# Mixer of a hybrid decoder layer: masked scores one tile ahead, the norm's second half behind them, the state product ahead of half the projection, and the expert decode in 4-byte numbers

## The edit

On VectorE the masked scores become a function of their own, called for the tile ahead behind `norm_first` (the residual sum and the statistics), and `norm_second` (the rest of the norm) comes behind them; `norm_first` itself moves behind the state update and the scaling of y. On TensorE the transposes KB stand ahead of the levels, the waits are split up, and the state product HN is made ahead of the quarters 2 and 3 of the projection. On SyncE the load of x stands behind the loads of the levels of the next body instead of right behind the storing of h1. In the decode the 2-byte arrays, their casts and their transposed order are dropped.

```diff
@@ SyncE, body @@
+                    else:
+                        sp.wait_ge(h1_stored, 16 * t)
+                        load_x(t - 1)
...
                     if not first(t):
                         sp.wait_ge(h1_ready, t)
                         sp.dma_start(h1_dram[t - 1], x_in[:, :]).then_inc(h1_stored, 16)
-                        sp.wait_ge(h1_stored, 16 * t)
-                        load_x(t)
@@ TensorE, body @@
                     if not first(t):
                         pe.wait_ge(levels_ready, t)
-                        pe.wait_ge(read["OUT"], t)
-                        pe.wait_ge(read["YD"], t)
                         pe.wait_ge(read["HN"], t)
-                        levels(t, 0)
-                    levels(t, 1)
                     for h in range(GLA_BLOCKS):
                         pe.transpose(place["KB"][:, h * P:(h + 1) * P], k_end[:, h * P:(h + 1) * P], ident[:, :])
                     pe.transpose(place["KB"][:, 512:512 + P], xsb[:, KC, :], ident[:, :]).then_inc(made["KB"], 1)
+                    if not first(t):
+                        pe.wait_ge(read["OUT"], t)
+                        levels(t, 0)
+                        pe.wait_ge(read["YD"], t)
+                    levels(t, 1)
...
-                    if not first(t):
-                        project(t - 1, 2)
-                        project(t - 1, 3)
                     pe.wait_ge(read["SN"], t + 1)
                     for g in range(2):
                         last = pe.matmul(place["HN"][:, g * 512:(g + 1) * 512], kb_nat[:, 512:512 + P],
                                          xend[:, g * 512:(g + 1) * 512], start=True, stop=True)
                     last.then_inc(made["HN"], 1)
+                    if not first(t):
+                        project(t - 1, 2)
+                        project(t - 1, 3)
@@ VectorE, mixer @@
+                def scores_front(t, s):
                     dve.tensor_copy(scal[:, s, :, :], ...).then_inc(scal_ready, 1)
...
                     for h in range(GLA_BLOCKS):
                         dve.wait_ge(made[f"L{h}"], t + 1)
                         dve.tensor_tensor(masked[:, :], place[f"L{h}"][:, :], ...)
                         dve.tensor_reduce(att[:, h, :], ...).then_inc(att_ready, 1)
...
+                    if first(t):
+                        scores_front(t, s)
...
                     dve.tensor_tensor(y_sb[:, :], y_sb[:, :], gate_in[:, 1, :], ALU.mult).then_inc(y_gated, 1)
-                    if not first(t):
-                        norm_first(t)
                     dve.wait_ge(made["HN"], t + 1)
...
                     last.then_inc(yg_ready, 1)
+                    if not first(t):
+                        norm_first(t)
+                    if not final(t):
+                        scores_front(t + 1, 1 - s)
                     if not first(t):
                         norm_second(t)
@@ VectorE, decode @@
-                        dve.tensor_copy(place16[0], bidx[:, h0:h1, :].rearrange("p h k -> p k h"))
...
-                        for half, marks in enumerate((row_first, iota16)):
-                            dve.tensor_copy(marks16[half], marks.unsqueeze(2).to_broadcast([P, TOPK, G]))
+                        dve.tensor_copy(vals[:, h0:h1, 0:1], vidx_f[:, h0:h1, 0:1])
+                        dve.tensor_tensor(vals[:, h0:h1, 1:TOPK], vidx_f[:, h0:h1, 1:TOPK],
+                                          vidx_f[:, h0:h1, 0:TOPK - 1], ALU.subtract)
...
-                        w4 = where16[:, 0:size].rearrange("p (j k h) -> p j k h", j=TOPK, k=TOPK)
+                        w4 = where[:, 0:size].rearrange("p (h k j) -> p h k j", k=TOPK, j=TOPK)
+                        w3 = where[:, 0:size].rearrange("p (a j) -> p a j", j=TOPK)
...
-                            link(dve.tensor_reduce(ihalf[half][:, picks].rearrange("p (h k) -> p k h", h=G),
-                                                   w4.rearrange("p j k h -> p k h j"), AX, ALU.add), pick_step)
+                            link(dve.tensor_reduce(ihalf[half][:, picks], w3, AX, ALU.add), pick_step)
```

More of the change, by code:

```diff
@@ L783, in _ @@
                 load_gates(0)
-                load_x(0)
+                sp.sem_inc(h1_stored, 16)
                 sp.dma_start(ln[:, :, :], a["ln1"]).then_inc(ln_loaded, 16)
@@ L812, in body @@
                         sp.dma_start(h1_dram[t - 1], x_in[:, :]).then_inc(h1_stored, 16)
-                        sp.wait_ge(h1_stored, 16 * t)
-                        load_x(t)
                 tiles(sp, body)
+                sp.wait_ge(h1_stored, 16 * TILES)
+                load_x(TILES - 1)
                 sp.wait_ge(y_root, TILES)
@@ L827, in _ @@
                 sp.dma_start(h1_dram[TILES - 1], x_in[:, :]).then_inc(h1_stored, 16)
-                sp.wait_ge(h1_stored, 16 * TILES)
+                sp.wait_ge(h1_stored, 16 * TILES + 16)
                 for done in early_done:
@@ L1182, in norm_second @@
                     dve.tensor_tensor(x_in[:, :], x_in[:, :], ln[:, 1, :], ALU.add).then_inc(h1_ready, 1)
+                def scores_front(t, s):
+                    dve.tensor_copy(scal[:, s, :, :], scalars[:, bass.ds(t, 1), :, :].rearrange("p t k h -> p (t k) h")
+                                    ).then_inc(scal_ready, 1)
+                    dve.wait_ge(scal_ready, t + 1)
+                    for h in range(GLA_BLOCKS):
+                        dve.wait_ge(made[f"L{h}"], t + 1)
+                        dve.tensor_tensor(masked[:, :], place[f"L{h}"][:, :],
+                                          level_mask[:, :, :].rearrange("p l u -> p (l u)"),
+                                          ALU.mult).then_inc(read[f"L{h}"], 1)
+                        dve.wait_ge(read[f"L{h}"], t + 1)
+                        dve.tensor_reduce(att[:, h, :], masked[:, :].rearrange("p (l u) -> p u l", u=P),
+                                          AX, ALU.add).then_inc(att_ready, 1)
+                        dve.wait_ge(att_ready, GLA_BLOCKS * t + h + 1)
                 def body(t, s):
@@ L1198, in each @@
                         return scal[rows, s, kind, hs].unsqueeze(2).to_broadcast([n, hs.stop - hs.start, width])
-                    dve.tensor_copy(scal[:, s, :, :], scalars[:, bass.ds(t, 1), :, :].rearrange("p t k h -> p (t k) h")
-                                    ).then_inc(scal_ready, 1)
-                    dve.wait_ge(scal_ready, t + 1)
+                    if first(t):
+                        scores_front(t, s)
                     dve.wait_ge(read["X"], t + 1)
@@ L1207, in body @@
                     dve.tensor_tensor(heads(xend[:, :], 64), heads(xs[:, :], 64), each(4, 64), ALU.mult)
[L1209 to L1217, removed]
                     dve.tensor_tensor(heads(skip[:, :], 64), heads(xs[:, :], 64),
@@ L2279, in top_picks @@
                     some = list(enumerate(hs))[side * G // 2:(side + 1) * G // 2]
[L2281 to L2284, removed]
                     def raw(q):
@@ L2386, in top_picks @@
                              pick_step)
-                        link(dve.tensor_copy(place16[1], place_half[1][:, picks].rearrange("p (h k) -> p k h", h=G)), pick_step)
                     if 32 <= c < 38:
                         half = (c - 32) // 3
-                        w4 = where16[:, 0:size].rearrange("p (j k h) -> p j k h", j=TOPK, k=TOPK)
-                        shape = [P, TOPK, TOPK, G]
+                        w4 = where[:, 0:size].rearrange("p (h k j) -> p h k j", k=TOPK, j=TOPK)
+                        w3 = where[:, 0:size].rearrange("p (a j) -> p a j", j=TOPK)
+                        wide_shape = [P, G * TOPK, TOPK]
                         if c in (32, 35):
-                            link(dve.tensor_tensor(w4, place16[half].unsqueeze(1).to_broadcast(shape),
-                                                   marks16[half].unsqueeze(2).to_broadcast(shape),
+                            marks = (row_first, iota16)[half]
+                            link(dve.tensor_tensor(w3, place_half[half][:, picks].unsqueeze(2).to_broadcast(wide_shape),
+                                                   marks.unsqueeze(1).to_broadcast(wide_shape),
                                                    (ALU.is_ge, ALU.is_equal)[half]), pick_step)
                         if c in (33, 36):
-                            link(dve.tensor_tensor(w4, w4, names16[half].unsqueeze(2).to_broadcast(shape), ALU.mult), pick_step)
+                            names = (vals, vidx_f)[half][:, half * PHEADS + h0:half * PHEADS + h1, :]
+                            link(dve.tensor_tensor(w4, w4, names.unsqueeze(2).to_broadcast([P, G, TOPK, TOPK]),
+                                                   ALU.mult), pick_step)
                         if c in (34, 37):
-                            link(dve.tensor_reduce(ihalf[half][:, picks].rearrange("p (h k) -> p k h", h=G),
-                                                   w4.rearrange("p j k h -> p k h j"), AX, ALU.add), pick_step)
```

(1 more changed line is left out.)

## The program it belongs to

```python
def step(state, inp):                       # GLA, per chunk
    scores = jnp.einsum('bhtd,bhsd,bhtsd->bhts', qi, ki, decay)
    o = (jnp.einsum('bhts,bhse->bhte', scores, vi)
         + jnp.einsum('bhtd,bhde->bhte', qi * jnp.exp(b), state))
    ...
# SSD: y = y_diag + y_off + d_skip * xs, gated, RMS-normalized
mix = jnp.concatenate([o, y], axis=-1) @ w_out
h = layer_norm(ALPHA * h + mix, ln1_g, ln1_b)
h = layer_norm(ALPHA * h + memory_cross_attention(h, mem, ...), ln2_g, ln2_b)
# retrieval
s_top, i_top = lax.top_k(scores, 16)
cand = s_top[..., 0, :, None] + s_top[..., 1, None, :]
best, c_idx = lax.top_k(cand, 16)
i1 = jnp.take_along_axis(i_top[..., 0, :], c_idx // 16, axis=-1)
i2 = jnp.take_along_axis(i_top[..., 1, :], c_idx % 16, axis=-1)
expert = i1 * 128 + i2
out = sum over the 128 picks of gate * gelu(u[expert] . x) * v[expert]
```

## Where the time went without the edit

| what | us |
|---|---|
| median of 3 runs | 3667.46 (3661.23 to 3668.33) |
| the profiled execution, its own time | 3665.13 |
| its span in the profile | 3663.3 |
| busy in the span: TensorE / VectorE / ScalarE / GpSimd | 3020.9 / 2347.4 / 1042.0 / 1767.7 |
| mixer: one stretch of 69 us (833 to 902), TensorE / VectorE / ScalarE busy | 61.47 / 47.38 / 21.17 |
| the same stretch: mean granted TensorE clock | 0.93 |
| wait of VectorE for the projection, 8 times in all | 75.1 |
| mixer, tile from 902 us on: first masked product starts, last reduce ends | 910.05, 922.82 |

### One profiled run, no edit

One profiled execution on the slowest core, in us unless ns is written; L12 is line 12 of the kernel. 1 busy time (PEld: TensorE's weight loads), 2 busy tenths in 40 slices (PEclk: granted clock), 3 DMA queues, 4 the chain that ended last, 5 costly groups with the idle time before them and its releaser, 6 DMA issues.

```text
span 3663.3 us, 41284 instructions
## 1 busy us (share of the span) xinstructions
PE 3020.9 (82%) x14442; PEld 2044.2 (56%) x14442; DVE 2347.4 (64%) x5005; ACT 1042.0 (28%) x2819; POOL 1767.7 (48%) x1592
## 2 busy tenths in 40 slices
PE   8999988898999866666676634689999888999994
PEld 5878875656665533233233302467777666777771
DVE  3450037767612788898888878876566687666664
ACT  2320122422311323443343212222223222232222
POOL 2342200000000477777776766676565577655556
PEclk9999999999999988777877756789999956999996
DMA  3322242212314699999999999999999999999998
GB/s 126 121 92 92 98 170 83 61 50 67 102 75 197 240 394 409 404 399 404 410 402 379 409 409 356 361 394 409 409 409 409 408 337 342 409 410 409 409 409 336
DMA packets 311848, 1081.43 MB, mean 295 GB/s; under 512 B 33248, under 2 KB 56416, under 8 KB 309616
## 3 DMA queue, kind: packets, MB, share of 16 engines
q0 software_dynamic: 221184, 805.40, 56.3%
q1 hardware_dynamic: 90480, 273.68, 19.6%
HBM read 1042.78 MB, written 36.18 MB: 295 GB/s over the span
## 4 chain that ended last, share of the span: by engine, by line
DMA 25%; PE 15%; POOL 10%; DVE 10%; issue 6%; ACT 2%; POOLq 0%; DVEq 0%; ACTq 0%
DMA arena<-in_u_dram,idx 20%; DMA arena<-in_v_dram,idx_v 5%; POOL arena L1632 5%; POOL arena L1615 5%; PE small L1784 4%; DVE arena L2173 4%; PE acc L1667 4%; PE wide L1801 3%; PE small L1772 2%; DVE idx_v L2399 1%; DVE gates_v L2399 1%; PE acc L1865 1%; ACT gelu_v L1942 1%; DVE arena L2441 0%; PE small L1874 0%
## 5 line engine op out<-in xcount | busy, mean ns | idle before, releaser
L1615 POOL DMA_INDIRECT arena<-in_u_dram,idx x768 | 792.4, 1032 | 1188.4 <-DVE idx L2402 755.9
L1632 POOL DMA_INDIRECT arena<-in_v_dram,idx_v x752 | 812.4, 1080 | 385.3 <-issue 210.1
L1667 PE MATMUL acc<-arena 128*32 128x512 f32 x3008 | 494.6, 788 | 413.8 <-DMA arena<-in_v_dram,idx_v 392.1
L2173 DVE CUSTOM_DVE_ANT_0 arena<-arena,h 128x1024 f32<-128x1024 f32 x348 | 424.2, 1224 | 367.7 <-DMA arena<-in_u_dram,idx 366.9
L2173 DVE CUSTOM_DVE_ANT_0 arena<-arena,wide 128x1024 f32<-128x1024 f32 x420 | 508.3, 1217 | 139.7 <-DMA arena<-in_u_dram,idx 135.6
L1667 PEld LDWEIGHTS acc<-arena 128*32 128x32 f32 x3008 | 102.4, 130 | 671.6 <-issue 613.2
L1784 PE MATMUL small<-pwq 128*128 128x256 f32 x2048 | 465.7, 380 | 0.1
L1784 PEld LDWEIGHTS small<-pwq 128*128 128x128 f32 x2048 | 386.0, 190 | 81.3 <-issue 26.2
L1958 ACT ACTIVATE arena<-comb,w_v 128x32 f32<-128x32 f32 x768 | 199.0, 311 | 272.2 <-PE acc L1667 238.0
L412 PE MATMUL group<-w_nat_high,x_parts 128*128 128x512 f32 x768 | 239.4, 393 | 3.8 <-ACT arena L544 3.8
L2051 ACT ACTIVATE arena<-small 128x256 f32<-128x256 f32 x128 | 49.4, 386 | 657.5 <-PE small L1784 657.5
(11 more groups left out here) (347 smaller groups left out, 4638.4 us busy)
## 6 DMA issues: line engine op xcount, KB each, us to landing
pwq<-in_uT_dram SPq DMA_DIRECT2D x128, 512.0 KB, 9.0
pwq<-in_v_dram SPq DMA_DIRECT2D x128, 512.0 KB, 6.8
arena<-in_w_nat_dram SPq DMA_DIRECT2D x6, 2048.0 KB, 8.7
nat_dram<-stage SPq DMA_DIRECT2D x48, 256.0 KB, 2.2
arena<-in_u_dram,idx POOLq DMA_INDIRECT x768, 9.0
arena<-in_v_dram,idx_v POOLq DMA_INDIRECT x752, 9.0
scanT_dram<-stage SPq DMA_DIRECT2D x22, 512.0 KB, 2.9
arena<-in_w_tr_dram SPq DMA_DIRECT2D x18, 512.0 KB, 3.7
```

The source lines that it names most:

```text
L1615: pool.indirect_dma_start(out=u_ring[:, g % U_RING, :], out_offset=None, in_=peer_u, in_offset=bass.IndirectOffsetOnAxis(ap=idx[:, t % KEP ...
L1632: pool.indirect_dma_start(out=v_row(g), out_offset=None, in_=peer_v, in_offset=bass.IndirectOffsetOnAxis(ap=idx_v[:, t % KEPT, n:n + 1], a ...
L1667: last = pe.matmul(acc[c * QUAD:(c + 1) * QUAD, half * 512:(half + 1) * 512], spread_row(at), v_row(at)[:, half * 512:(half + 1) * 512], s ...
L2173: dve.tensor_tensor_reduce(out=row, in0=row, in1=against, scale=1.0, scalar=0.0, op0=ALU.mult, op1=ALU.add, accum_out=act_u[:, (n // TOPK) ...
```

## Measured

New time over old: 1.003, so close to no change.

The changed kernel takes 3680.72 us (median of 27 runs), the kernel before, run beside it, 3667.83 us. The ratio is 1.003 with a 95% interval of 1.0021 to 1.0038: slower by 0.3%, which is about 11 us (the two medians lie 12.9 us apart), where 28 us less were forecast. The profiled execution took 3675.33 us, its span is 3673.0 us.

What follows compares the result with a forecast made beforehand. The mixer loop was taken as 29.7 us of VectorE chain plus 39.4 us of TensorE, less overlap; later the DMA engines set the pace. 3667.5 - 25 (mixer) - 3 (decode) = 3639 us, range 3612 to 3656.

Steps and rivals of the forecast that it cites:

- The masked scores behind the statistics start the output product some 11 us earlier: Mixer tile: scores ready 16.7 us after the projection's end, TensorE ready at about 18.5, so the output product starts 11 us earlier.
- Without the late loads a tile would take about 60 us: Mixer tile: the earlier output product alone would give a tile of about 60 us, against 68.2 before.
- The loads come late because the h1 store, which waits for the norm's rest, now stands ahead of them: SyncE, mixer: storing h1 waits until 20.1 us, ahead of the next loads; exponents start at 28 to 29 instead of 23.7.
- 4.6 us are given back. A tile of 64.6 us saves 3.6 us: Mixer tile: decay products end at about 35.6 us, TensorE wants them at 31; the 64.6 us tile includes that wait.
- Six equal tiles, and 3 us more in the second: Mixer total: the tile's saving of 3.6 us comes six times, 22 us, with 3 more in the second tile.
- The decode: even per tile, 3 us saved ahead of the gathers: Decode: slower 4-byte products, shorter reduce, no casts: even per tile, 3 us saved where tile 0's choice is on the chain.
- the way to no gain: Mixer and decode: late loads cost each tile the full 8 us, decode adds time between gathers: 3670 us; no separate chance given.

## Afterwards

### Why the prediction was wrong

**What the change cost, and why.** The change makes the kernel slower (3680.7 us, 3667.8 before) because TensorE now stands idle 6.1 to 6.7 us in each of five tiles of the mixer, and runs the next 14 us at a granted clock of 0.52. It waits there for the SSD's decay products. VectorE makes them only behind the exponents of the next tile, and these wait 4.95 us for loads that SyncE issues only after the store of h1 (the first norm's result, by way of DRAM). The tile grew from 68.2 to 71.6 us. With only the store moved behind those loads it took 60.1 us and the kernel 3620.3 us. With the loads left late and the wait filled by seven useless matmuls the tile took 65.0 to 65.5 us and the kernel 3654.9 us. The mixer accounts for 8.5 us at its last norm. Of those, 5.4 are left at the first gather, and the rest of the 0.3% (about 11 us) comes behind it and isn't traced.

**The masked scores behind the statistics start the output product some 11 us earlier: right.** It starts 17.5 us after the norm's first operation, which waits for the projection's end (787.90 less 770.38), forecast 18.5. Before it was 28.8, counted the same way (926.04 less the norm's start in this row of the kernel before):

```profile
897.28 1.22 DVE L1161 SCALAR_TENSOR_TENSOR x_in<-x_in,mix_bank 128x1024 f32<-128x1024 f32 x1 [10.28 <-PE mix_bank L851]
```

The prediction put the projection's end at 896.3 and so had 29.7. It also took TensorE for mostly idle from there to 926.0. The window 897.3 to 926 of the kernel before has it busy for 21.92 of 28.7 us, at a mean clock of 0.82. The forecast of 11 us didn't rest on that, but the low clock in that window was passed over.

**Without the late loads a tile would take about 60 us: right.** 60.1 us were measured with the store moved behind the loads.

**The loads come late because the h1 store, which waits for the norm's rest, now stands ahead of them: right, in mechanism and size.** The exponents start 28.2 us after the projection's end, forecast 28 to 29; the decay products are ready at 35.9, forecast 35.6. TensorE was ready for them at 29.7, forecast 31, so the wait was 6.2 us and not 4.6.

**"4.6 us are given back. A tile of 64.6 us saves 3.6 us": this step failed.** These are the forecast's sum for TensorE's wait for the decay products and for the tile with it. I took the wait at its own length and let TensorE go on at full speed behind it, so the slow stretch stood in the sum at nothing. The idle time was 6.2 us, of which 5.05 are owed to the late loads. The clock then fell to 0.52, and the same instructions took 6.6 us more: 32 products at 3.51 us per 16 instead of 1.89, the identity's matmuls at 2.0 instead of 1.1, the quarter of the projection behind them at 8.51 instead of 7.08. 64.6 plus 6.6 is 71.2, and 71.6 was measured. The tile with the wait filled by seven matmuls, 65.0 to 65.5 us, comes within 1 us of the one I had forecast. Instead of 3.6 us won per tile, 3.4 to 3.7 are lost. The warning lay in the trace of the kernel before: the window 918 to 924 shows the clock at 0.51 behind a partly idle stretch, and there eight matmuls for the decays took 1.91 us instead of 1.05. The Trainium skill says so too, in "TensorE: Matmul & The Clock Gate", section "HAM oscillation — how this bites in real kernels": a wait for data between bursts of matmuls sends the clock to half rate, so that each next burst starts slow. The traces agree: 1.00 before the wait, 0.52 behind it, and 1.00 throughout once the wait is filled. Not every wait did this: behind the 1.15 us that are left with the store moved, the clock stayed at 1.00.

**Six equal tiles, and 3 us more in the second: wrong in the count.** Five tiles have the wait. The sixth prepares no next tile, has no wait, and takes 58.6 us, 9.5 less than before. The first norm starts 2.4 us later instead of 3 us earlier. Its tile's last two quarters of the projection start at 612.75, before at 610.27, with the state product (1.98 us) now ahead of them; what each part of the change has to do with that wasn't tested. Sum for the mixer: 2.4 + 17.4 for five tiles - 9.5 - 1.7 behind the last = 8.6 us later, and 8.5 are seen at the last norm, where a gain of 25 was forecast.

**The decode: even per tile, 3 us saved ahead of the gathers: right in size with the mixer's part, smaller without, and not to be seen in the time.** A product of 2048 numbers went from 1.22 to 2.29 us, the reduce from 3.6 to 2.28. The decode alone gave a ratio of 1.0004 (0.9993 to 1.0016). With both parts the first gather of the chain came 3.2 us earlier than with the mixer's part alone (1334.95 and 1338.11 us of the profile). With the decode alone it came 0.6 us earlier than before (1329.21 and 1329.76), and the very first gather 1.7 (1200.1 and 1201.8). No run shows a gain at the end. The Trainium skill has these two products in "VectorE: DVE Perf Modes", section "The perf-mode tier table (the rule you actually need)": 1224 ns for 2048 two-byte numbers and 2293 ns for four-byte ones. The traces agree, with 1219 and 2287 ns.

**Named as the way to no gain: the loads' lateness.** The prediction gave that 8 us per tile, with a loss in the decode beside it, and a small chance. The true path began in just that place, but its larger half was the clock, and that isn't in the prediction.

### What to carry to other kernels

A wait on TensorE can have two prices, its length and the slow stretch behind it: here one of 6.2 us had both, and one of 1.15 us only the first. In a tight loop price both, and look in the trace of before for stretches at the low clock. A new order can put such a stretch where TensorE sets the pace. When a step is moved on a compute engine, follow what each DMA queue waits for in program order. A store that waits for the moved step holds back every load behind it, and here that one place was worth 60 us.

### What the runs showed of the hardware that was not expected

- Added work made the kernel faster. Seven float32 matmuls of 512 columns per tile, 6.17 us whose result nobody reads, in a wait of 6.2 us, took 26 us off the whole (3680.7 to 3654.9 us). The granted clock stayed at 1.00.
- The slow stretch is longer than the idle one: 6.2 us idle, and about 14 us at 0.52 behind it.
- A float32 matmul of 512 columns shows as two instructions, which follow each other every 0.43 us (28 of them for 14 matmuls, 12.18 us).
- The same 2048 numbers took VectorE's reduce 3.63 to 3.70 us as two-byte numbers read with a stride of 128 numbers (16 picks of 8 heads), and 2.28 us as four-byte numbers in a row. No run changed only the one or the other.
